# FFN1's down tiles wait per bank, memory attention goes by pairs of heads, FFN2's down tiles go by output half

### What does this kernel compute?

```
h = x + 1/2 * SwiGLU_1(RMSNorm(x))
h = h + W_out [ ConvGroup(n) || DiffAttnGroup(n) ],   n = RMSNorm(h)
h = h + MemoryCrossAttention(RMSNorm(h), RMSNorm(mem))      (4 heads, 256 memory tokens)
h = h + 1/2 * SwiGLU_2(RMSNorm(h))
y = RMSNorm_final(h)
```

### Which lines change?

It touches three places. (1) `down1`: each of a half's four banks has its own wait for `hT_ready`, and the group's one wait is gone. (2) Memory attention: scores of pair 0 come ahead of the folds of the last two heads, pair 0 is turned, then pair 1's scores are made; the mix runs per pair with 128 columns and is placed between the steps of pair 1; the filling products are gone; banks are renumbered (`x_turn` writes banks 2 and 3, `MIXED_BANK` changes). ScalarE and VectorE take their steps in the matching order. (3) `down2`: a tile holds four chunks by 512 outputs; the 44 pieces run through all 22 chunks of output half 0 and then half 1. Half 0 is copied after the sixth tile, folded in the middle of the seventh, added, squared and reduced after the eighth. The last sum over partitions takes half 1's four squares as they are, without a reduction.

```diff
@@ -78,7 +78,7 @@
         return (6, 7, 1)[b % 3]
-    return {"q": 0, "out": 2, "xq": 4, "xv": 6, "xo": 2, "down2": 2}[kind] + b
+    return {"q": 0, "out": 2, "xq": 4, "xv": 4, "xo": 2, "down2": 2}[kind] + b
@@ -91,7 +91,7 @@
-MIXED_BANK = (6, 7, 2, 3, 4, 5, 0, 1)
+MIXED_BANK = (4, 5, 6, 7, 0, 1, 2, 3)
@@ -540,7 +540,7 @@
                 act.wait_ge(mem_col_r, 1)
-                act.activation(pT[:, 0, p * P:(p + 1) * P], bank[:, 6, p * P:(p + 1) * P], ACT.Copy,
+                act.activation(pT[:, 0, p * P:(p + 1) * P], bank[:, 2, p * P:(p + 1) * P], ACT.Copy,
@@ -666,13 +666,14 @@
                     copy_rows("xk", 2 * i, n)
-                    if i:
+                    if i in (1, 2):
...
                     if i == 3:
-                        xk_copy(3)
...
                         x_exps(0)
+                        xk_copy(2)
+                        xk_copy(3)
@@ -698,9 +699,10 @@
                     ffn2_step(FC + i, n)
-                    if i == FC // 2 - 1:
+                    if i == 7:
+                        own_square(2, 0)
+                    elif i == FC // 2 - 1:
                         copy_rows("down2", 1, n)
-                        own_square(2, 0)
@@ -965,7 +967,7 @@
                 dve.wait_ge(xp_turned, p + 1)
-                dve.tensor_scalar(pT[:, 1, p * P:(p + 1) * P], bank[:, 7, p * P:(p + 1) * P], mem_col[:, 1:2], None,
+                dve.tensor_scalar(pT[:, 1, p * P:(p + 1) * P], bank[:, 3, p * P:(p + 1) * P], mem_col[:, 1:2], None,
@@ -1123,14 +1125,15 @@
                     copy_rows("xk", 2 * i + 1, n)
-                    if i:
+                    if i in (1, 2):
...
                     if i == 3:
+                        x_maximum(0)
+                        xk_copy(2)
+                        x_fold(0)
                         xk_copy(3)
-                        x_maximum(0)
-                        x_fold(0)
+                        pT_copy(0)
                         x_maximum(1)
-                        pT_copy(0)
@@ -1152,13 +1155,14 @@
                     ffn2_step(FC + i, n)
-                    if i == FC // 2 - 1:
+                    if i == 5:
                         copy_rows("down2", 0, n)
+                    elif i == 7:
                         add_own(2, 0, 0.5)
+                        own_reduce(2, 0)
+                        own_gain(2, 0)
+                    elif i == FC // 2 - 1:
                         add_own(2, 1, 0.5)
-                        own_reduce(2, 0)
-                        own_reduce(2, 1)
-                        own_gain(2, 0)
@@ -1320,28 +1324,23 @@
-            def keep_halves_busy(times, to):
-
-                for _ in range(times):
-                    halved(bank[:, to, 0:P], ones, ones[:, :], True, True)
-
...
                 for t in range(MT):
-                    last = halved(bank[:, 6 + t, p * P:(p + 1) * P], xp[:, p, t * P:(t + 1) * P], xfold[:, p, :],
+                    last = halved(bank[:, 2 + t, p * P:(p + 1) * P], xp[:, p, t * P:(t + 1) * P], xfold[:, p, :],
...
-            def mix():
-
-                pe.wait_ge(pT_act, 2)
-                pe.wait_ge(pT_dve, 2)
-                for j in range(DC):
+            def mix(p, chunks):
+
+                heads = slice(p * P, (p + 1) * P)
+                for j in chunks:
                     for t in range(MT):
-                        last = halved(bank[:, MIXED_BANK[j], 0:M], mem_raw[:, t, j * P:(j + 1) * P],
-                                      pT[:, t, :], t == 0, t == MT - 1)
-                    last.then_inc(mm_done, 1)
+                        last = halved(bank[:, MIXED_BANK[j], heads], mem_raw[:, t, j * P:(j + 1) * P],
+                                      pT[:, t, heads], t == 0, t == MT - 1)
+                    if p:
+                        last.then_inc(mm_done, 1)
@@ -1386,10 +1385,10 @@
                         pe.wait_ge(lam_exped, 1)
-                    else:
-                        pe.wait_ge(hT_ready, DC * g + HALF * half)
...
                     for j in range(HALF):
+                        if (g, half) != (0, 0):
+                            pe.wait_ge(hT_ready, DC * g + HALF * (half - 1) + j + 1)
@@ -1502,17 +1501,24 @@
                     last.then_inc(w_used, 1)
-                    if i:
+                    if i in (1, 2):
...
                     if i == 3:
+                        rows_copied("xk", 4)
+                        x_scores(0)
+                        fold_query(2)
                         fold_query(3)
-                        x_scores(0)
+                        x_turn(0)
                         x_scores(1)
-                        x_turn(0)
-                        keep_halves_busy(9, 0)
+                        pe.wait_ge(pT_act, 1)
+                        pe.wait_ge(pT_dve, 1)
+                        mix(0, range(0, 5))
                         x_turn(1)
-                        keep_halves_busy(7, 0)
-                        mix()
+                        mix(0, range(5, 6))
+                        pe.wait_ge(pT_act, 2)
+                        pe.wait_ge(pT_dve, 2)
+                        mix(0, range(6, 8))
+                        mix(1, range(DC))
@@ -1542,18 +1548,22 @@
                 elif kind == "down2":
-                    pe.wait_ge(gu_hidden, i + 1)
-                    for b in range(2):
-                        for k in range(2):
-                            c = 2 * i + k
-                            last = own_product(bank[:, rows_bank(("down2", b)), :], c, hid[:, c, :],
-                                               own_cols(n, k * D + b * 4 * P, 4 * P), FC)
+                    for k in range(4):
+                        b, c = divmod(4 * i + k, FC)
+                        if b == 0:
+                            pe.wait_ge(gu_hidden, c // 2 + 1)
+                        if k == 2 and i == 6:
+                            fold_rows("down2", 0)
+                        last = own_product(bank[:, rows_bank(("down2", b)), :], c, hid[:, c, :],
+                                           own_cols(n, k * 4 * P, 4 * P), FC)
...
                     if i == FC // 2 - 1:
-                        fold_rows("down2", 0)
                         fold_rows("down2", 1)
-                        own_sums(2)
+                        pe.wait_ge(own_parts, 5)
+                        pe.wait_ge(own_sq, 6)
+                        sum_over_partitions(bank[:, 0, 0:OWN], [sq_parts[:, 0, :]] + [squares[:, c, :] for c in range(4, DC)]
+                                            ).then_inc(own_stat, 1)
@@ -1625,7 +1635,8 @@
         elif kind == "down2":
-            t = block_of(w["ffn2_w_down"], c * 2 * P, (c + 1) * 2 * P, (0, D))
+            parts = [divmod(4 * c + k, FC) for k in range(4)]
+            t = np.concatenate([w["ffn2_w_down"][r * P:(r + 1) * P, b * 4 * P:(b + 1) * 4 * P] for b, r in parts], axis=1)
...
```

### What did one profiled run look like?

How to read it: one execution, slowest core, us unless ns; L and a number is a source line. 1 busy time by engine, 2 the same in 40 slices (tenths; PEclk the granted TensorE clock), 3 DMA queues, 4 the chain that set the end, 5 groups by cost and what they waited for, 6 DMA issues and landing times.

```text
span 599.2 us, 7559 instructions; the slowest of 8 cores (594.2 to 599.2 us)
## 1 busy us (share of the span) xinstructions
PE 579.4 (97%) x3250; PEld 426.0 (71%) x3250; DVE 270.1 (45%) x346; ACT 171.8 (29%) x232; POOL 116.2 (19%) x72
## 2 busy tenths in 40 slices
PE   5899999999999999999999999999999999999995
PEld 5578888888888888888888887647867357544442
DVE  2837544445354354354353433892942442132213
ACT  4724322123122222232222311662025332122111
POOL 2689996000000000000000000526810000000000
PEclk7889999999999999999999999999999999999998
DMA  7996223123232232231212322496459999999990
GB/s 198 329 321 215 94 72 140 72 85 126 70 125 86 71 140 71 86 125 70 72 70 71 140 71 91 185 290 212 169 184 341 313 337 342 339 345 322 331 341 21
DMA packets 18164, 106.14 MB, mean 177 GB/s; under 512 B 2769, under 2 KB 3921, under 8 KB 6098
## 3 DMA queue, kind: packets, MB, share of 16 engines
q1 hardware_dynamic: 18128, 105.65, 52.2%
q10 hardware_dynamic: 2, 0.00, 0.0%
HBM read 105.38 MB, written 0.26 MB: 176 GB/s over the span
## 4 chain that ended last, share of the span: by engine, by line
PE 93%; DVE 3%; DMA 2%; ACT 1%; issue 1%; SPq 0%; ACTq 0%
PE bank L1201 22%; PE bank L1202 22%; PE bank L1203 22%; PE bank L1208 15%; PE bank L1219 6%; PE bank L1243 2%; DMA hT<-in_xT 2%; PE bank L1220 1%; DVE n_lo L830 1%; PE bank L1266 1%; PE bank L1267 1%; DVE w_lo L1173 1%; ACT n_hi L466 0%; DVE o_r L826 0%; PE bank L1256 0%
## 5 line engine op out<-in xcount | busy, mean ns | idle before, releaser
L1201 PE MATMUL bank<-n_hi,w_hi 128*128 128x512 f32 x384 | 153.0, 398 | 8.2 <-DVE w_lo L1173 8.2
L1202 PE MATMUL bank<-n_lo,w_hi 128*128 128x512 f32 x384 | 151.6, 395 | 0.0
L1203 PE MATMUL bank<-n_hi,w_lo 128*128 128x512 f32 x384 | 151.3, 394 | 0.0
L814 DVE TENSOR_TENSOR w_lo<-w_raw,w_hi 128x2048 fp32r<-128x2048 f32 (+1 forms) x37 | 83.3, 2255 | 34.2 <-ACT w_hi L456 34.2
L1201 PEld LDWEIGHTS bank<-n_hi,w_hi 128*128 128x128 f32 x384 | 73.2, 191 | 25.7 <-issue 10.2
L456 ACT ACTIVATE w_hi<-w_raw 128x2048 fp32r<-128x2048 f32 (+1 forms) x37 | 68.6, 1860 | 71.2 <-PE bank L1203 68.1
L1203 PEld LDWEIGHTS bank<-n_hi,w_lo 128*128 128x128 f32 x384 | 73.4, 191 | 15.5
L1202 PEld LDWEIGHTS bank<-n_lo,w_hi 128*128 128x128 f32 x384 | 73.4, 191 | 15.3 <-issue 0.2
L1201 PE MATMUL bank<-h_hi,w_hi 128*128 128x512 f32 x176 | 68.7, 390 | 1.7 <-issue 1.7
L1203 PE MATMUL bank<-h_hi,w_lo 128*128 128x512 f32 x176 | 68.5, 389 | 0.0
L1202 PE MATMUL bank<-h_lo,w_hi 128*128 128x512 f32 x176 | 68.5, 389 | 0.0
(11 more groups left out here) (214 smaller groups left out, 662.9 us busy)
## 6 DMA issues: line engine op xcount, KB each, us to landing
w_raw<-in_weights SPq DMA_DIRECT2D x94, 1024.0 KB, 13.7
hT<-in_xT SPq DMA_DIRECT2D x4, 512.0 KB, 9.6
w_raw<-in_weights SPq DMA_DIRECT2D x4, 256.0 KB, 9.0
memT_raw<-in_memT SPq DMA_DIRECT2D x1, 1024.0 KB, 23.4
w_raw<-in_weights SPq DMA_DIRECT2D x2, 512.0 KB, 3.6
mem_raw<-in_mem SPq DMA_DIRECT2D x1, 1024.0 KB, 10.6
const<-in_constants SPq DMA_DIRECT2D x1, 416.5 KB, 12.4
out_yT<-y SPq DMA_DIRECT2D x1, 256.0 KB, 2.6
```

The costliest lines, as they stand in the source:

```text
L814: dve.tensor_tensor(w_lo[s][:, 0:w], w_raw[s][:, 0:w], w_hi[HI_SLOT[n]][:, 0:w].bitcast(F32), ALU.subtract).then_inc(w_lo_dve, 1)
L1201: pe.matmul(dst, w[0], x[0], start=first, stop=False)
L1202: pe.matmul(dst, w[0], x[1], start=False, stop=False)
L1203: return pe.matmul(dst, w[1], x[0], start=False, stop=last)
```

### How long did it take before?

| | us |
|---|---|
| median of 3 runs | 599.86 (599.39 to 613.11) |
| the profiled execution | 600.94 |
| its span on the slowest core (core 1) | 599.2 |
| PE busy | 579.4 (97%) |
| VectorE busy | 270.1 (45%) |
| ScalarE busy | 171.8 (29%) |
| GpSimd busy | 116.2 (19%) |

### What was expected?

PE was taken to bound the kernel (93% of the chain of waits). FFN1 -1.3, memory attention -1.55 and FFN2's down tiles -0.1 sum to -2.95 us: 599.86 - 2.95 = 596.9 us, range 595.4 to 599.3.

### Did it help?

The edit hardly moved the run time (-0.49%).

The changed kernel takes 597.82 us (median of 9 runs), the one before 601.34 us (median of 9 runs on the same chip): a ratio of 0.9951, 95% interval 0.9937 to 0.9964, that is 2.2 to 3.8 us less. By the bound of 2% it is no change, by the interval it is faster. In some executions, four of these nine before and one of nine after, some cores run at a lower granted clock and the time is over 2% longer: ratios leave these out, and without them the two medians are 600.72 and 597.69 us. Those stand 3.0 us apart, where the sum said 2.95. The forecast of 596.9 us was made against a median of 599.86 us for the kernel before, so it lies 0.9 us under the measured time although the difference fits.

What follows compares the result with a forecast made beforehand.

Steps and rivals of the forecast that it cites:

- the sum: Whole kernel: the terms for FFN1, memory attention and FFN2's down tiles together take 2.95 us off; chance 0.50.
- FFN1, -1.3: FFN1's last down group: waits per bank gain PE 1.98 us, of which 1.3 us remains; bounds -0.99 and -1.98.
- VectorE's chain: Ahead of the spread product: VectorE's work up to the diagonal moves by only 0.99 us, so PE waits for it.
- Memory attention, -1.55: Memory attention: dropping fillers saves 3.5 us, new waits take some back, net -1.55 us; bounds -0.5 and -3.3.
- The load: Memory attention's lull: ScalarE's 1.28 us table load, not VectorE's maximum, decides when the exponential and first turn start.
- The down tiles, -0.1: FFN2's down tiles: 0.9 us less at the end against 0.8 us for the mid-stream fold; bounds -0.5 and +0.3.
- The step at the fold: FFN2's seventh down tile: the first half's fold in mid-stream costs 0.8 us, a step of 0.9 to 1.0 us.
- the reductions' 0.67: Kernel's end: VectorE's reductions leave the chain, saving the 0.67 us they ran beyond the end of the squares.
- The clock: Memory attention's new lull: granted clock stays 1.00, since dense scores stand on both sides.
- The first rival: Memory attention's lull: clock falls once on a slowest core, 1.65 us lost, leaving -1.3, 598.6 us; chance 0.27.
- The transfers: FFN2's last weight tile: lands where wanted, core 5 or 3 waits for it; core 5 ends at 596.0 us.
- the second rival: Weight queue: the feed does not start earlier with PE, leaving -1.9 us, 598.0 us; chance 0.10.

Runs made afterwards that it cites:

- the bare lull: Changed kernel with the last two heads' folds ahead of the first pair's scores, so only the first turn fills the wait; ratio 0.9956 to the kernel before.
- all three edits: Changed kernel with VectorE's norm ahead of the split, table load and VectorE's maximum and identity moved ahead, first half's fold two products later; 595.72 us, ratio 0.9915.

### Why was the prediction right, and where a step missed?

- **FFN1, -1.3: measured -1.26.** PE gained 2.22 us and not 1.98, mostly since behind each restart the next product had been late too (a step of 0.31 for 0.23). Of this VectorE's chain took 0.89 back ahead of the spread product, as said, and 0.07 went behind it. Putting the diagonal ahead of the split gave the 0.89 back. The diagonal ends at 399.68 and the product starts 0.14 us later, where I had 0.1.
- **Memory attention, -1.55: measured -1.66.** The idles were 0.38 and 1.23 us for 0.45 and 1.4. The load does decide, by 0.2 us. There was no wait before the second turn, and 0.3 us were lost ahead of the seventh chunk, both as said. The second pair's scores didn't wait.
- **The down tiles, -0.1: measured -0.17**, but of two terms that were each too large. The step at the fold cost 0.64 us and not 0.8, because I held the step of the earlier trace rows against the mean pitch (0.22) where the step between pairs is 0.39. The end gave 0.79 and not 0.9. On core 1 the earlier fold gave 0.09, the add and the squares 0.46, and the three more operands cost 0.34, all as said. What missed is the reductions' 0.67, which gave 0.59: the sum starts 0.14 us behind the end of the squares (589.90 to 590.04), where before it started 0.06 us behind the last reduction (593.94 to 594.00).
- **The clock: right for the changed kernel, in part by luck, since the reason did not hold.** I took no fall because dense scores stand on both sides of the lull. The run without fillers has dense scores ahead of its idles and a dense mix behind, and falls on six of eight cores. The first rival at 0.27 was a real mechanism at its real price, 1.68 us; the order by pairs stays clear of it on all eight cores of every profile that has it. The Trainium skill, TensorE: Matmul & The Clock Gate, section "A second HAM failure mode: psum-queue depth-cycling", tells of a kernel that cycles through PSUM banks, in which short idles between groups of matmuls come often enough to make the clock swing. The kernel without fillers agrees (idles of 1.46 and 0.55 us, then 0.52 on core 0), the changed kernel with idles of 0.38 and 1.23 us does not (1.00), and the bare lull, one long idle of 1.90 us (1.00), hardly tests it.
- **The transfers: the step that failed.** I expected a wait for weights at the last tile on core 5 or 3, and an end of 596.0 on core 5. There was no wait, and core 5 ended at 592.7. The last tile's slack, from its landing to its first product, is 0.92 to 3.93 us in the changed kernel, and 3.84 on core 5. I had read one execution's slack of 0.26 us as a property of core 5. (My sum had 2.1 us for the last tile's products and so no slack at all; the trace has 1.9.) From the issue of the 44th tile from the end (434 to 440, where the queue fills) to the last landing, thirteen profiles give 143.7 to 148.4 us. The means of the eight cores over these profiles are 145.5 to 146.2, so no core is slow as such: the length differs by some 2 us either way from core to core and from one execution to the next, and what sets it is open. About 1 us may go with the chip: the kernel with attention alone has a mean of 146.2 on one chip and 145.1 on another.
- **What holds of the transfers.** They do start earlier with PE: counted from FFN1's last gate product, the 44th tile from the end is issued at 79.01 us before and at 77.77 after, 1.24 less (medians; all cores within 0.05), so the second rival, that the feed does not start earlier, falls. On the first of the two chips the mean length is 146.2 with attention alone and 146.4 to 146.5 in the three other kernels run there (waits alone, down layout alone, no fillers). So it does not shrink by the 1.66 us that attention gains, and the 0.2 to 0.3 us between them are within its spread. The profiles before and after (146.8 and 145.1) differ by more; which chip each profile is from is not on record, so they don't settle it. Most of what is won behind 440 comes out of the slack, and with it gone some core waits: two of eight in one of the two profiles with attention alone, two of eight with all three edits.

### What carries over to other kernels?

When a wait is removed, look at once who was late by less than that wait, and at what stands ahead of it in its own queue: 0.9 us were lost to a weight split that nobody wanted yet, and 1.1 us to a table load and to copies ahead of a maximum and an identity, and reordering gave back both. Filling products can be an insurance and not a loss: here they cost 1.07 us on every core and saved 1.68 us on six of eight. Take them out alone and look at every core, since the clock may fall on some and the slowest sets the time. Here a new order of real work replaced them. Price a step in a product stream against the step at that very place, not against the mean pitch, and a margin of the transfers against its spread over cores and executions, not against the core that showed least.

### What was unexpected of the hardware?

- The same lull (1.27 and 1.26 us of work in 3.27 us) was followed by a granted clock of 0.52 on core 0 and of 1.00 on core 1 of one execution; one bare idle of 1.90 us between dense scores lowered it on none of the eight cores of its profile.
- Products of 512 columns with 64-column weights start in pairs, 0.03 us apart, every 0.43 us. A fold put behind a pair costs 0.47 us over the usual step of 0.39.
- The time that the saturated weight queue takes for the same bytes varies by about 2 us either way between cores and executions (143.7 to 148.4), with no core slower in the mean and about 1 us between two chips.
